# Two-layer decoder trunk on one core: norms by token tile, modulation biases added on GpSimd, a norm at the start of the program, level operands ahead of the take

## Chip, cores and metric

The kernel runs on one core of a Trainium2 chip. The metric is the device time of one execution, in microseconds (us), as the median of several runs. Engines are named as in the profile: PE is TensorE's matmul, PEld its weight load, DVE is VectorE, ACT is ScalarE, POOL is GpSimd and SP is SyncE. A q behind a name (SPq, ACTq, POOLq) means the engine's instruction queue, which also issues the DMA transfers.

## What is computed

Both layers do the same: a modulated RMS norm, a mixer of three head groups, a gated residual, a second modulated norm, a mixture of experts, a gated residual. All data is fp32, with 256 tokens of width 1024.

```python
for l in range(DEPTH):                       # DEPTH = 2
    mod = c_act @ ada_w[l] + ada_b[l]        # (1024) @ (1024, 6144) + bias
    sh_m, sc_m, g_m, sh_f, sc_f, g_f = split(mod, 6)
    h = rms_norm(x, norm_mix_w[l]) * (1 + sc_m) + sh_m
    mix = hybrid_mixer(h, ...)               # in projection, SSD, HGRN2, RG-LRU, out projection
    x = x + g_m * mix
    h = rms_norm(x, norm_ffn_w[l]) * (1 + sc_f) + sh_f
    x = x + g_f * moe_ffn(h, ...)            # router, 8 of 64 experts and a shared one
return rms_norm(x, final_norm_w)
```

In the RG-LRU group a gate r gives `log_a = -c*r*softplus(-lambda)`, `a = exp(log_a)` and the weight `sqrt(-expm1(2*log_a))` of the input. In the HGRN2 group the attention of a chunk is built up in levels: level i joins neighbouring blocks of 2^(i-1) tokens.

## The kernel before

Tokens lie on partitions in two tiles of 128 (TT = 2), or features lie on partitions in 8 chunks (KD = 8) of 256 columns. Every engine has a program of its own, written out by hand; each runs in order, and they meet only at semaphores. Nothing is scheduled by a planner: the order of the code is the order on the engine.

**Start.** SP loads the first part of the modulation weight, `ada_first`, in 8 transfers of 1 MB (L438), and then `w_in` units of 1 MB into a ring of six slots (L444). POOL issues the bias rows and two more 1 MB units `ada_w` (L765, L777). ACT's queue issues `c`, `x`, nine pieces of a table of constants (L481), then 34 transfers of small parameters for both layers (L496 to L503) and the masks. PE waits for all nine pieces of constants and then computes the first modulation pass (`ada_unit`, L1354 and L1364): per pass one matmul of `spread` with the bias rows (0/1 matrix, L1354) that starts the sum in bank pb2, then 8 units of four 32-row matmuls. ACT copies the sum to SBUF (L558), PE turns it into columns (`ada_cols`, L1372), DVE makes the two modulation vectors `modc` (L864, L865). DVE has waited for the parameters of both layers before that. Then it scales x by the norm (`normed`, L857, L859), PE transposes it (`turn`, L1389, 16 transposes), and DVE applies the modulation chunk by chunk to give `hT` (L943), and copies the turned parameters to `pcol` (L947). PE's projections (`project`, L1420 and L1426) need hT and pcol.

**Modulation in the gaps of the projections.** There are 8 passes in all (`ADA_PASSES`); the units of the seven later ones are put behind projections by a table of slots (`ADA_SLOTS`). POOL loads their weights into two buffers, each load once the unit two before it has been used.

**Levels.** After the projections come levels 0 to 7 and a cross term. DVE makes the exponent differences of level i+1 (`level_in`, L1095 and L1096), ACT takes their exponential (`decay`, L656), DVE merges the result of level i-1 from PSUM into `attn` (`take`, L1111) and then makes the operands of level i (`level_out`, L1104 and L1105). PE computes level i (L1672) from them. PE also needs the results of level i-2 taken, since two pairs of banks alternate. The RG-LRU work is set into this loop: `lru_weight` behind level 2 (L1121 to L1125, with a reciprocal of 128 x 1024 values), `lru_state` behind level 4. PE fills in units 0 to 3 of the output projection (`project_out`, L1684).

**End of the mixer.** PE runs projections 4 and 5, waits for the HGRN2 rows of `yT` (L1176), runs 6, then `ada_cols` and `ada_gates` (L1379) of the second half of the modulation, then 7. Only after the whole of 7 does DVE add the gated result to x (L1188, L1189, four halves), then copy the new gates (L1192). ACT squares both token tiles and takes one root (L701, L703); its queue issues the router's weights, `rw` (L698), before that. Norm, turn and modulation follow as above (L859, L1389, L1198), and then the router's logits (L1760).

**Experts.** PE goes through pairs of experts in steps of one shape (L1465, L1476, L1498, L1525, L1536), while SP streams the weights. At the end DVE adds the gated sum to x (L1323, L1327), and the second layer starts with `ada_cols` and the norm.

## Time and profile before

| | us |
|---|---|
| median of three runs | 1939.06 (1933.61 to 1942.01) |
| time of the profiled execution | 1938.49 |
| its span | 1936.6 |
| PE busy in it | 1797.0, 93% of the span |
| DVE busy | 555.1 |
| ACT busy | 382.5 |
| POOL busy | 56.0 |
| expert pairs, both layers | about 545 us each |

The span is what the rows measure. Around it lie 1.9 us, which a change of the program doesn't touch. PE's busy time is near the span, so a microsecond counts where PE waits for it or does it. The engine of a row is busy for its second number; what stands in brackets is how long it had been idle before, and what ended that.

### The profile page before, as it was taken

How to read it: one execution, taken by the hardware profiler on the slowest of the kernel's cores; microseconds unless marked ns; L12 is line 12 of the kernel's file. 1: busy time of each engine (PE TensorE's matmuls, PEld its weight loads, DVE VectorE, ACT ScalarE, POOL GpSimd, SP SyncE). 2: the span in 40 equal slices, each digit the busy share in tenths (PEclk: the TensorE clock that was granted, in tenths of full speed). 3: DMA queues.
4: the chain of work that ended last, by engine and by line, in shares of the span. 5: the costliest groups of instructions: out<-in, count | busy, mean ns of one | idle time of the engine just before them, and what ended most of it. 6: DMA issues, size and time to landing. Idle time of an engine off the chain costs nothing.

```text
span 1936.6 us, 24378 instructions
## 1 busy us (share of the span) xinstructions
PE 1797.0 (93%) x8818; PEld 1032.0 (53%) x8819; DVE 555.1 (29%) x1133; ACT 382.5 (20%) x695; POOL 56.0 (3%) x202
## 2 busy tenths in 40 slices
PE   2999997979999999999989999787999999999996
PEld 0667775444444444444457788444544444444443
DVE  0422167242211111111144115834221111111112
ACT  1013242011111111111121323401111111111111
POOL 0001000000110000000000000000011000000000
PEclk9999999889999999999989999897999999999998
DMA  9676731139999999999947543113899999999992
GB/s 360 199 279 244 254 109 44 65 115 361 409 408 410 408 394 389 389 391 392 365 138 259 198 152 131 44 44 114 308 407 409 409 409 398 388 391 390 393 390 79
DMA packets 185371, 553.52 MB, mean 286 GB/s; under 512 B 19920, under 2 KB 65976, under 8 KB 181200
## 3 DMA queue, kind: packets, MB, share of 16 engines
q1 hardware_dynamic: 170640, 506.64, 69.4%
q0 software_dynamic: 8064, 42.00, 5.5%
q10 hardware_dynamic: 6592, 3.86, 0.7%
q8 instruction: 49, 0.80, 0.2%
q14 instruction: 26, 0.21, 0.0%
HBM read 551.40 MB, written 1.05 MB: 285 GB/s over the span
## 4 chain that ended last, share of the span: by engine, by line
PE 84%; DVE 8%; issue 3%; ACT 2%; DMA 2%; ACTq 1%; DVEq 0%
PE pb L1465 25%; PE pb L1525 13%; PE pb L1426 9%; PE pb L1476 8%; PE pb L1536 7%; PE pb L1420 5%; PE pb L1684 3%; PE pb L1364 2%; PE pb L1442 1%; PE pb L1488 1%; DMA sel<-in_consts 1%; PE pb L1490 1%; PE pb L1498 1%; PE pb L1672 1%; DMA ada_w<-in_ada_w 1%
## 5 line engine op out<-in xcount | busy, mean ns | idle before, releaser
L1465 PE MATMUL pb<-ring,xe 128*64 128x512 f32 x1632 | 372.2, 598 | 0.0
L1525 PE MATMUL pb<-ring,hidT 128*64 128x512 f32 x1088 | 248.5, 597 | 7.0
L1426 PE MATMUL pb<-hT,ring 128*128 128x256 f32 x1024 | 228.9, 383 | 3.5 <-DVE pcol L947 3.5
L1426 PEld LDWEIGHTS pb<-hT,ring 128*128 128x128 f32 x1024 | 193.7, 191 | 43.6 <-issue 15.5
L1465 PEld LDWEIGHTS pb<-ring,xe 128*64 128x64 f32 x1632 | 108.2, 136 | 199.8 <-issue 199.3
L894 DVE SCALAR_TENSOR_TENSOR h<-sg,wslot,pb 128x256 f32<-128x256 f32 x68 | 32.7, 481 | 560.5 <-ACT sg L522 533.1
L1476 PE MATMUL pb<-pick,xthi 128*128 128x256 f32 x576 | 156.6, 305 | 1.7 <-issue 1.7
L522 ACT ACTIVATE sg<-pb 128x256 f32<-128x256 f32 x72 | 27.4, 384 | 655.7 <-PE pb L1465 632.0
L923 DVE TENSOR_TENSOR ylo<-pb,yhi 128x512 fp32r<-128x512 f32 x136 | 94.1, 692 | 204.2 <-ACT yhi L546 204.2
L1525 PEld LDWEIGHTS pb<-ring,hidT 128*64 128x64 f32 x1088 | 85.9, 136 | 123.6 <-issue 123.6
L1476 PE MATMUL pb<-pick,xtlo 128*128 128x256 f32 x576 | 142.7, 281 | 0.0
L1476 PEld LDWEIGHTS pb<-pick,xthi 128*128 128x128 f32 x576 | 108.7, 189 | 57.7 <-issue 57.7
L1684 PE MATMUL pb<-ring,yT 128*128 128x512 f32 x256 | 120.3, 625 | 7.7 <-DVE yT L1176 7.7
L546 ACT ACTIVATE yhi<-pb 128x512 fp32r<-128x512 f32 x136 | 81.2, 597 | 220.2 <-PE pb L1525 220.2
L1465 PE MATMUL pb<-ada_w,xe 128*64 128x512 f32 x544 | 124.2, 598 | 0.0
L1536 PE MATMUL pb<-yhi,put 128*128 128x512 f32 x272 | 114.2, 420 | 2.8 <-DVE ylo L923 2.8
L1476 PEld LDWEIGHTS pb<-pick,xtlo 128*128 128x128 f32 x576 | 109.2, 190 | 0.5 <-issue 0.5
L1536 PE MATMUL pb<-ylo,put 128*128 128x512 f32 x272 | 106.7, 392 | 0.0
L1420 PE MATMUL pb<-ring,hT 128*128 128x256 f32 (+1 forms) x448 | 92.4, 363 | 0.0
L1684 PEld LDWEIGHTS pb<-ring,yT 128*128 128x128 f32 x256 | 51.4, 204 | 70.8 <-issue 61.2
L1536 PEld LDWEIGHTS pb<-yhi,put 128*128 128x128 f32 x272 | 50.9, 187 | 67.4 <-issue 53.5
L1420 PEld LDWEIGHTS pb<-ring,hT 128*128 128x128 f32 x448 | 79.9, 191 | 11.2 <-issue 1.9
(312 smaller groups left out, 1520.7 us busy)
## 6 DMA issues: line engine op xcount, KB each, us to landing
ring<-in_exp_down SPq DMA_DIRECT2D x136, 1024.0 KB, 9.3
ring<-in_exp_gate SPq DMA_DIRECT2D x204, 512.0 KB, 7.4
ring<-in_exp_up SPq DMA_DIRECT2D x204, 512.0 KB, 9.1
ring<-in_w_in SPq DMA_DIRECT2D x44, 1024.0 KB, 6.1
ada_w<-in_ada_w POOLq DMA_DIRECT2D x40, 1024.0 KB, 7.4
ada_w<-in_exp_gate SPq DMA_DIRECT2D x68, 512.0 KB, 7.6
ada_w<-in_exp_up SPq DMA_DIRECT2D x68, 512.0 KB, 9.1
ring<-in_w_out SPq DMA_DIRECT2D x16, 1024.0 KB, 4.9
```

Source lines behind the costliest of these rows:

```text
L522: A(sg[:, side, :], pb[4 + side][:, 0:DE], ACT.Silu).then_inc(S["silu_g"], 1)
L546: A(yhi[:, 512 * half:512 * half + 512], pb[6 + half][:, :], ACT.Copy).then_inc(S["y_hi"], 1)
L894: V.scalar_tensor_tensor(h[:, 0, :], sg[:, 0, :], wslot[:, :], pb[4][:, DE:2 * DE], ALU.mult, ALU.mult).then_inc(S["h_ready"], 1)
L923: V.tensor_tensor(ylo[:, c], pb[6 + half][:, :], yhi[:, c].bitcast(fp32), ALU.subtract).then_inc(S["y_lo"], 1)
L1364: ins = M(pb[2][32 * g:32 * g + 32, :], cact[:, kk:kk + 1].broadcast_to([P, 32]), w[:, 512 * g:512 * g + 512], start=False, stop=ada_ends( ...
L1420: ins = M(bank[:, n * t:n * t + n], hT[:, k, P * t:P * t + P], ring_unit(u)[:, n * k:n * k + n], start=k == 0, stop=k == KD - 1)
L1426: ins = M(bank[:, T * c:T * c + T], w, hT[:, k, :], start=k == 0, stop=k == KD - 1)
L1465: ins = M(pb[4][rows, :], xe[:, q // 2, kk, cols], w[:, :, k, :], start=kk == 0, stop=kk == KD - 1)
L1476: ins = M(pb[6 + k // 2][:, T * (k % 2):T * (k % 2) + T], part[:, t, d:d + P], pick[:, which, t, :], start=t == 0 and part is xthi, stop=t ...
L1525: ins = M(pb[6 + half][rows, :], hidT[:, 0, P * hc + ROOM * side:P * hc + ROOM * side + ROOM], pair_slot(which, 4 + side)[:, c:c + 512], s ...
L1536: ins = M(pb[2 * t + half][:, :], put[:, P * t:P * t + P], part[:, 512 * half:512 * half + 512], start=False, stop=last and part is ylo)
L1684: ins = M(pb[2 * t + half][:, :], yT[:, k, chunk(t)], ring_unit(U_OUT + i)[:, c:c + 512], start=i == 0 and k2 == 0, stop=i == 7 and k2 == 1)
```

## The change

- **Start.** The constants come in one transfer into one tile (`consts`). ACT squares x as soon as it lands, tile by tile, before it issues the parameters; only layer 0's are waited for (layer 1's and the masks follow later). POOL holds its first `ada_w` loads until all of `ada_first` has landed. PE turns the normed x first, into banks 0, 1, 3 and 6, and then runs the first modulation pass. DVE adds its bias.
- **Bias rows.** The eight matmuls with `spread` go. For later passes POOL adds the bias (`bias_add`) behind the load of the second unit of the next pass.
- **Norms by token tile.** `rms`, `normed` and `turn` work on one tile at a time, and ACT applies the modulation to half of the chunks (`modulated`). Zeroing `bd` moves behind that.
- **Levels.** `level_out(i)` comes before `take(i-1)`. `lru_weight` uses a**2 + 1 in place of the reciprocal, with a Square on ACT, and stands one level later, as does `lru_state`.
- **End of the mixer.** `ada_gates` moves ahead of projection 6; the last projection runs tile by tile, and DVE starts on tile 0 when it is done. ACT copies the gates. The router's weights are issued behind both squares.
- **Between the layers.** The second layer's `ada_cols` and parameters come before the last scatter.

```diff
@@ ACT, start
-            cuts = [(ident, P), (tri, P), (neg, P), (ones, P), (lt8, 64), (iota, EXTRA), (spread, P), (sel4, 4), (sel2, 2)]
...
+            act.dma_start(consts[:, :], a["consts"]).then_inc(const_in, 16)
...
+            def rms(t, junk, done):
+
+                A(junk[:, t, :], x[:, t, :], ACT.Square, accum_out=ss[:, t:t + 1]).then_inc(done, 1)
+                act.wait_ge(done, 2 * t + 1)
+                A(ss[:, 2 + t:3 + t], ss[:, t:t + 1], ACT.Sqrt, scale=1.0 / D, bias=eps[:, :]).then_inc(done, 1)
+
+            def modulated(i, dst, banks, chunks, ready):
+
+                act.wait_ge(S["modc"], 2 * i + 2)
+                for b in (1, 3):
+                    act.wait_ge(chunks, b + 1)
...
-            for l in range(L):
-                small_params(l)
-            act.dma_start(masks[:, :, :], a["masks"].rearrange("p (l t) -> p l t", l=LEVELS)).then_inc(masks_in, 16)
@@ ACT, levels and second norm
                 for j in range(LRU_J):
                     A(lru_a[:, j, :], lru_r[:, j, :], ACT.Exp, scale=lruc[:, 3, j:j + 1]).then_inc(S["lru_tanh"], 1)
+                act.wait_ge(S["lru_tanh"], 2 * LRU_J)
+                A(lru_u, lru_a, ACT.Square).then_inc(S["lru_tanh"], 1)
                 decay(4)
+                decay(5)
                 act.wait_ge(S["lru_w"], 1)
                 A(lru_u, lru_u, ACT.Sqrt).then_inc(S["lru_sqrt"], 1)
-                decay(5)
+                decay(6)
...
-                act.wait_ge(S["x_mid"], 4)
+                for t in range(TT):
+                    act.wait_ge(S["x_mid"], 2 * t + 2)
+                    rms(t, xn2, S["ss_ffn"])
                 act.dma_start(rw[:, :, :], a["router_w"][l].rearrange("(p k) e -> p k e", p=P)).then_inc(S["router_in"], 16)
@@ POOL
+            def bias_add(n):
+
+                l, i, part = ADA_PASSES[n]
+                b = "AB".index(part)
+                rows = (ada_ffn if i else ada_mix)[:, b, :]
+                pool.wait_ge(bias_in[b], 16 * (n // 2 + 1))
+                pool.wait_ge(ada_rows, n + 1)
+                G.tensor_tensor(rows, rows, ada_bias[:, b, :], ALU.add).then_inc(ada_biased, 1)
...
             bias_load(0)
+            pool.wait_ge(first_in[-1], 32)
@@ DVE, first layer
+                if l == 0:
+                    for t in range(TT):
+                        normed(t, xn, S["ss_mix"], S["xn_ready"])
+                    params_now(0)
+                    dve.wait_ge(bias_in[0], 16)
+                    dve.wait_ge(ada_used, ADA_START)
+                    V.tensor_tensor(ada_mix[:, 0, :], pb[2][:, :], ada_bias[:, 0, :], ALU.add).then_inc(ada_rows, 1)
+                    modulation(0, pb[4])
@@ DVE, levels
-                    link(V.tensor_scalar(lru_u, lru_v, 1.0, None, ALU.add))
-                    link(V.reciprocal(lru_u, lru_u))
-                    V.scalar_tensor_tensor(flat(lru_u), flat(lru_v), 2.0, flat(lru_u), ALU.mult, ALU.mult).then_inc(S["lru_w"], 1)
+                    V.scalar_tensor_tensor(flat(lru_u), flat(lru_u), 1.0, flat(lru_v), ALU.add, ALU.mult).then_inc(S["lru_w"], 1)
...
+                    level_out(i)
                     take(i - 1)
-                    level_out(i)
-                    if i == 2:
+                    if i == 3:
                         lru_weight()
-                    if i == 4:
+                    if i == 5:
                         lru_state()
-                take(LEVELS - 1)
@@ PE
-                    M(pb[2][:, :], spread[:, :], ada_bias[:, b, :], start=True, stop=False, skip_group_check=True)
...
                 project_out(5)
+                pe.wait_ge(S["o_root"], 2)
+                pe.wait_ge(ada_biased, ada_pass(l, 1, "B") + 1)
+                ada_gates(ada_ffn, pb[6:8])
                 pe.wait_ge(S["yT_ready"], 9)
                 project_out(6)
                 ada_cols(ada_ffn, pb[5])
-                ada_gates(ada_ffn, pb[6:8])
-                project_out(7)
+                project_last(7)
```

On DVE, in the levels, before (the names: xdec holds the running sums, xh the exponent differences, xdt and y the two operands, z the merged attention; the first rows are those of levels 1 and 2):

```order
L1095 TENSOR_TENSOR xh<-xdec 128x256x2
L1096 TENSOR_TENSOR xh<-xdec 128x256x2
L1111 COPY_PREDICATED z<-masks,pb 128x512 x2
L1104 TENSOR_TENSOR xdt<-qkg,xh 128x512
L1105 TENSOR_TENSOR y<-qkg,xh 128x512
L1095 TENSOR_TENSOR xh<-xdec 128x128x4
L1096 TENSOR_TENSOR xh<-xdec 128x128x4
L1111 COPY_PREDICATED z<-masks,pb 128x512 x2
L1104 TENSOR_TENSOR xdt<-qkg,xh 128x256x2
L1105 TENSOR_TENSOR y<-qkg,xh 128x256x2
L1121 TENSOR_SCALAR hT<-xbcT 128x1024
L1122 RECIPROCAL hT<-hT 128x1024
```

The same place in the changed kernel:

```order
L1140 TENSOR_TENSOR xh<-xdec 128x256x2
L1141 TENSOR_TENSOR xh<-xdec 128x256x2
L1149 TENSOR_TENSOR xdt<-qkg,xh 128x512
L1150 TENSOR_TENSOR y<-qkg,xh 128x512
L1158 COPY_PREDICATED z<-masks,pb 128x512 x2
L1140 TENSOR_TENSOR xh<-xdec 128x128x4
L1141 TENSOR_TENSOR xh<-xdec 128x128x4
L1149 TENSOR_TENSOR xdt<-qkg,xh 128x256x2
L1150 TENSOR_TENSOR y<-qkg,xh 128x256x2
L1158 COPY_PREDICATED z<-masks,pb 128x512 x2
```

The operands now stand ahead of the merge, and the reciprocal is gone.

On PE at the start of the program, before, up to the first projection (sel, spread and ident are pieces of the constants):

```order
L1354 MATMUL pb<-ada_bias,spread 128x512
L1364 MATMUL pb<-ada_first,cact 32x512 x32
L1372 MATMUL pb<-sel,ada_mix 64x2 x16
L1552 MATMUL pb<-ident,prow_now 128x116
L1389 MATMUL pb<-ident,z 128x128 x16
L1426 MATMUL pb<-hT,ring 128x256 x16
```

And in the changed kernel:

```order
L1433 MATMUL pb<-consts,z 128x128 x16
L1402 MATMUL pb<-ada_first,cact 32x512 x32
L1417 MATMUL pb<-consts,prow_now 128x116
L1410 MATMUL pb<-consts,ada_mix 64x2 x16
L1470 MATMUL pb<-hT,ring 128x256 x16
```

The 16 transposes of the normed x went from last to first, and the bias matmul is gone.

On PE at the end of the mixer, from projection 5 to the router, in the changed kernel:

```order
L1728 MATMUL pb<-ring,yT 128x512 x8
L1423 MATMUL pb<-ada_ffn,consts 128x512 x2
L1728 MATMUL pb<-ring,yT 128x512 x8
L1410 MATMUL pb<-consts,ada_ffn 64x2 x16
L1739 MATMUL pb<-ring,yT 128x512 x8
L1433 MATMUL pb<-consts,xn 128x128 x16
L1819 MATMUL pb<-rw,h2T 128x64 x16
```

The two matmuls of `ada_gates` (L1423) stood between the 16 of `ada_cols` and the last projection, and now stand ahead of projection 6.

## Rows read from the trace of the kernel before

**Rows 1.** Windows: busy time by engine, then granted clock, DMA share, GB/s.

```profile
0.00:35.00 35.00, 0.23 (x1) 0.24 (x3) 0.33 (x4) 1.50 (x3) 4.02 (x10) 1.00 0.97 371
...
130.00:230.00 100.00, 99.68 (x554) 75.61 (x553) 17.27 (x23) 29.95 (x40) 9.76 (x16) 1.00 0.75 264
...
320.00:980.00 660.00, 633.13 (x3030) 314.86 (x3030) 155.07 (x345) 105.83 (x223) 12.71 (x74) 0.98 0.85 330
```

**Rows 2.** Timeline of the start: us, duration, engine, what, idle time before.

```profile
34.77 2.07 PE L1354 MATMUL pb<-ada_bias,spread 128*128 128x512 f32 x2 [34.77 <-DMA sel<-in_consts]
...
44.38 0.91 DVE L935 MEMSET bd<- 128x1024 f32 x1 [9.27 <-DMA pall<-in_router_bias]
...
45.91 2.09 PE L1372 MATMUL pb<-sel,ada_mix 128*64 128x2 f32 x32 [0.82 <-ACT ada_mix L558]
...
51.20 3.71 DVE L943 TENSOR_SCALAR hT<-pb,modc 128x256 f32<-128x256 f32 x8 [1.21 <-PE pb L1389]
...
55.30 8.83 PE L1426 MATMUL pb<-hT,ring 128*128 128x256 f32 x32 [1.88 <-DVE pcol L947]
```

**Rows 3.** DMA issues up to 60 us: KB each, median us to landing.

```profile
ada_w<-in_ada_w POOLq DMA_DIRECT2D x2, 1024.0 KB, 18.5
```

**Rows 4.** The tile ada_first: its eight transfers, first and last issue, time to landing.

```profile
L438 SPq DMA_DIRECT2D ada_first<-in_ada_w x8: 400/475/701, 0.8 to 4.6; - x8
...
DMA to landing us min/median/max: 5.2/18.9/28.0
```

**Rows 5.** Timeline of PE at a later bias row.

```profile
63.97 1.02 PE L1354 MATMUL pb<-ada_bias,spread 128*128 128x512 f32 x2
64.92 1.06 PE L1364 MATMUL pb<-ada_w,cact 128*32 128x512 f32 x8
```

**Rows 6.** Waits over the whole span: us in total, times, longest.

```profile
PE pb L1672 <- DVE y L1105: 23.9, 10, 2.6
PE pb L1716 <- DVE y L1164: 5.2, 2, 2.6
```

**Rows 7.** Timeline in the levels of layer 0.

```profile
287.43 1.06 ACT L656 ACTIVATE xh<-xh 128x1024 f32<-128x1024 f32 x1
...
290.10 3.78 PE L1672 MATMUL pb<-xdt,y 128*128 128x128 f32 x16 [2.60 <-DVE y L1105]
...
290.84 6.55 DVE L1122 RECIPROCAL hT<-hT 128x1024 f32<-128x1024 f32 x1
...
301.03 1.33 DVE L1111 COPY_PREDICATED z<-masks,pb 128x512 f32<-128x512 uint32 x2
```

**Rows 8.** Timeline of PE at the end of the mixer of layer 0.

```profile
357.37 7.03 PE L1684 MATMUL pb<-ring,yT 128*128 128x512 f32 x16
...
368.25 9.89 PE L1684 MATMUL pb<-ring,yT 128*128 128x512 f32 x16 [3.85 <-DVE yT L1176]
...
380.09 3.25 PE L1379 MATMUL pb<-ada_ffn,sel 128*128 128x512 f32 x4
...
383.14 7.50 PE L1684 MATMUL pb<-ring,yT 128*128 128x512 f32 x16
```

**Rows 9.** Timeline from the last projection to the logits, layer 0.

```profile
390.83 0.69 DVE L1188 TENSOR_TENSOR tmp<-pb,gates 128x512 f32<-128x512 f32 x1 [10.38 <-issue]
...
396.64 0.34 ACTq L698 DMA_DIRECT2D rw<-in_router_w  x1
...
397.03 1.06 ACT L701 ACTIVATE xn<-x 128x1024 f32<-128x1024 f32 x1 [38.19 <-DVE x L1189]
...
406.50 5.73 PE L1760 MATMUL pb<-rw,h2T 128*128 128x64 f32 x32 [1.63 <-DVE h2T L1198]
```

**Rows 10.** Last line on the tile rw: both transfers.

```profile
DMA to landing us min/median/max: 7.2/7.3/7.5
```

**Rows 11.** Timeline between the layers.

```profile
990.66 0.50 PE L1536 MATMUL pb<-yhi,put 128*128 128x512 f32 x1 [1.41 <-DVE ylo L923]
...
1006.63 8.66 PE L1426 MATMUL pb<-hT,ring 128*128 128x256 f32 x39 [1.58 <-DVE pcol L947]
```

More of the change, by code:

```diff
@@ L511, in block_weights @@
                         act.dma_start(bd[64 * b:64 * b + 64, i, :, 64 * b:64 * b + 64], w[b]).then_inc(S["bd_in"], 16)
-            def rms(l, src, done):
-                for t in range(TT):
-                    act.wait_ge(x_done, 4 * l + 2 * t + 2)
-                    A(sqj[:, t, :], src[:, t, :], ACT.Square, accum_out=ss[:, t:t + 1]).then_inc(done, 1)
-                act.wait_ge(done, TT)
-                A(ss[:, 2:4], ss[:, 0:2], ACT.Sqrt, scale=1.0 / D, bias=eps[:, :]).then_inc(done, 1)
+            def rms(t, junk, done):
[6 more added lines that the diff above has]
+                    act.wait_ge(chunks, b + 1)
+                    for kk in (2 * b, 2 * b + 1):
+                        A(dst[:, kk, :], banks[b][:, T * (kk % 2):T * (kk % 2) + T], ACT.Identity,
+                          scale=modc[:, i, 0, kk:kk + 1], bias=modc[:, i, 1, kk:kk + 1]).then_inc(ready, 1)
             def silu_gate(side):
@@ L759, in bias_load @@
                 l, i, part = ADA_PASSES[n]
[L760 to L761 removed]
+                if n == 2:
+                    pool.wait_ge(ada_rows, 1)
+                elif n > 2:
+                    pool.wait_ge(ada_biased, n - 1)
                 b, g = "AB".index(part), 6 * i
@@ L1383, in turn @@
             def turn(src, dst_banks, ready, done):
-                pe.wait_ge(ready, TT)
-                for kk in range(KD):
-                    for t in range(TT):
+                for t in range(TT):
+                    pe.wait_ge(ready, t + 1)
+                    for kk in range(KD):
                         c = T * (kk % 2) + P * t
                         ins = TR(dst_banks[kk // 2][:, c:c + P], src[:, t, kk::KD], ident[:, :])
-                    if kk % 2:
-                        ins.then_inc(done, 1)
+                        if t and kk % 2:
+                            ins.then_inc(done, 1)
             emptied = []
@@ L1684, in project_out, with project_last @@
                                 ins = M(pb[2 * t + half][:, :], yT[:, k, chunk(t)], ring_unit(U_OUT + i)[:, c:c + 512],
-                                        start=i == 0 and k2 == 0, stop=i == 7 and k2 == 1)
+                                        start=i == 0 and k2 == 0, stop=False)
                     ins.then_inc(pe_unit, 1)
+                def project_last(i):
+                    wait_unit(pe, l, U_OUT + i)
+                    for t in range(TT):
+                        for k2 in range(2):
+                            for half in range(2):
+                                c = 1024 * k2 + 512 * half
+                                ins = M(pb[2 * t + half][:, :], yT[:, 2 * OUT_ROWS[i] + k2, chunk(t)],
+                                        ring_unit(U_OUT + i)[:, c:c + 512], start=False, stop=k2 == 1)
+                        ins.then_inc(S["out_rows"], 1)
+                    pe.wait_ge(S["out_rows"], TT)
+                    pe.sem_inc(pe_unit, 1)
                 pe.wait_ge(S["k_ready"], 1)
```

218 lines of the change are left out of this document (117 added, 101 removed).

## The prediction

> **What bounds the kernel now.** I read the page first, then the windows by stage, the timeline of each stage that the diff touches, and the list of waits. PE is busy for 93% of the span, and in the projections it has no gap at all (99.68 of 100 us) [rows 1]. The expert stage, over half of the span, is PE's too, with DMA at 0.85 of its capacity, and the change leaves its steps alone. So what is to be had lies in four places where PE stands still, and in matmuls that go away. The places: the start, where nothing projects before 55.30 us; the levels, where PE waits for DVE 12 times; the end of the mixer, up to the logits; the turn of the layers. At the start DMA is the busy one, with a share of 0.97 at 371 GB/s, while PE does 0.23 us of work [rows 1]. The sum is made against the profiled execution's own time, 1938.5 us, 0.6 below the median of 1939.1.
>
> **The start.** Before, PE waits until 34.77 us for the last piece of the constants, and DVE until 44.38 for the parameters of both layers; turn and modulation follow in a row [rows 2]. The eight pieces of ada_first were issued by 4.6 us and the last took 28.0, so it landed at about 32.6 [rows 4]. In the new order three things must have come in. First, x and constants: one transfer early in ACT's queue, done well before ada_first. Norm and turn are then hidden under it. Second, ada_first: two 1 MB loads of POOL no longer share the DMA engines with it [rows 3]; 2.1 MB at 371 GB/s is 5.6 us, so it lands at about 27. The last unit's matmuls are done by 29. Third, layer 0's 17 parameter transfers, which ACT now issues behind its squares (about 15 to 24 us). Nothing shows their landing alone. The lower bound is issue plus a few us, 27. The upper one is that they get through no faster than before: 34 of them and a few others between ada_first's landing (32.6) and 44.4 are 11.8 us, so 17 are 5.9 after 27, which is 33; with POOL's two loads now coming in just there, 35. I take 31.5, nearer to the upper end, because the queue is full in just that stretch.
>
> Behind them stands a chain: two copies (0.4), DVE's bias add with its latencies (0.8), ada_cols (2.1 in the row [rows 2]; PE has hardly worked, so up to 4 at the lower clock; I take 3.0), modc (0.45), half of the eight modulations on DVE (half of 3.71, 1.9, while ACT does the others), and then what is now in front of pcol: the zeroing of bd (0.91), two casts (0.4), pcol and its latency (0.45). That is 8.3, and the first projection starts at about 40 in place of 55.3: **15.3 us** less. The bounds are 35.5 and 44, so 19 to 11. The first w_in unit must be in by then. It queues behind ada_first and shares with POOL's two loads: 1 MB and 2.1 MB from 27 on at 371 GB/s is 35.5, so it is covered with 4 us to spare.
>
> **Bias rows.** A bias matmul takes 0.95 us (63.97 to 64.92) [rows 5]. The first of the eight is in the start already. The other seven stand in the stage where PE never rests [rows 1], so all seven count: **6.6 us**. POOL's add of 128 x 512 elements can hold back the weight load queued behind it by a microsecond or so. PE then waits where two units follow each other with nothing to spare; that could cost up to 3 us in all.
>
> **Levels.** PE waits 23.9 us for L1105 in ten waits and 5.2 for L1164 in two, 14.55 per layer [rows 6]. Each of the longer waits is 2.6: a take of 1.33 and the two operands behind it [rows 7]. With the operands first, PE can start on them while DVE merges. But the second operand pair of the layer isn't held up by the take. It waits for ACT's exponential, 287.43 to 288.49, which sits behind the gates' sigmoids, and level 2 starts at 290.10 [rows 7]; that stays. So the first two waits of a layer (2.1 and 2.6) only change places. Of the four later ones (9.85) I followed DVE's new order through with the rows' durations. Level 3 finds its operands ready. lru_state (about 4.9 of DVE) is now behind the take of level 4, so DVE gets to it only when PE has done level 4, but level 5 and a projection of 7 us on PE cover it. Level 6 comes out just in time, level 7 waits 1.7 and the cross term 0.6. That leaves 2.3 and saves 7.5 per layer, **15 us**. The reciprocal of 6.55 [rows 7] is what makes this fit: without it gone DVE would be 6 us late at level 4. In itself it was hidden under projection 0. If DVE runs a few tenths per step behind, level 6 begins to wait; I allow 5 per layer for that.
>
> **Gates and the last projections.** PE idles 3.85 us before projection 6, for DVE's two reciprocals of 128 x 512, which the change leaves. ada_gates, 3.05 us from its start to that of projection 7 [rows 8], moves into that hole and takes some 1.9 there: **6.1 us** for both layers. Projection 6 took 9.89 and 7 took 7.50, against 7.03 for projection 5 [rows 8]; the hole had lowered the clock. With a hole of 1.9 in place of 3.85, which is shorter than the 2.6 us waits in the levels, I expect most of the 3.3 us back, two thirds of it: **4.4** for both layers, between 0 and 6.6.
>
> **From the last projection to the logits.** It takes 15.9 us per layer: from 390.64 to 406.50 [rows 8, 9]. DVE's additions to x are 5.8 of it. With tile 0 added under the second half of the projection, 3.1 are left; ACT squares tile 1 alone (1.06 and 0.2 for reading it out), the root takes 0.3, the scaling of one tile 1.0, and turn and modulation on two engines some 2.7. Norm and modulation would be through 8.7 us after the projection. But the router's weights are next late: rw was issued at 396.64 and its landing takes 7.2 to 7.5 us [rows 9, 10], 13.2 after the projection, hidden by 2.6. The change issues it behind the second square, at 4.4, only 1.6 earlier. So it lands at 11.7 and the logits start there, 4.1 earlier than before: **8.2 us** for both layers, not 14.4.
>
> The Trainium skill ("DMA: Bandwidth & Descriptors", section on queues, rings and completion order) says that an engine takes turns between the queues it has work for. By that rule 0.25 MB of rw against SP's six expert loads should be in well before they are, and the logits would start at 8.7; the sum would be 6 us better. The row of 7.2 to 7.5 us [rows 10] does not look like a transfer with a fair share; that result is a rival below.
>
> **Between the layers.** ada_cols and the parameters' turn (2.5 on PE) now stand before the last scatter, which had waited 1.41 us [rows 11]: they cost 1.2. The norm by tiles, DVE's shorter list ahead of it and the shared modulation give 2.9: **1.7 us** in all. The merged semaphores elsewhere cost nothing that I can see, since PE's work covers them.
>
> **Sum.** 15.3 + 6.6 + 15 + 6.1 + 4.4 + 8.2 + 1.7 = 57.3, and 1938.5 - 57.3 = **1881 us**.
>
> **Rivals.**
> *The router's weights land in time.* They get their share of the DMA engines and the norm's chain sets the logits: 3.1 us more per layer, 1875. For it: 0.25 MB is little. Against it: the row. Chance 0.12. The other way round, their landing is tied to the end of SP's expert loads, which does not move: they land at 13.2 as before, and only the 2.6 that hid them are won, 3 us less in all, 1884. Chance 0.10.
> *The start stays DMA-bound.* Parameters, POOL's loads and w_in all come in behind ada_first and the last of them at 38 or so; first projection at 46: 1887. For it: the DMA share of 0.97. Chance 0.13.
> *DVE becomes the bound of the levels.* The take still stands before the next differences, and lru_state lets level 6 and 7 wait: 5 us per layer go, 1891. Chance 0.12.
> *It does not do what it says.* The start and the levels both give nothing, as what was waited for is only followed by something as late: 30 us less, 1911. Against it: both holes are walked through above. Chance 0.03, a third of it with so little left that the result is within 0.5%.
> *Slower: the experts become DMA-bound.* The stage of 545 us has 34 pairs per layer, 16.0 us for 6.3 MB each, which is 393 GB/s; below that rate every pair gets longer. If the new places in SBUF or the shifted start of the stream took the rate to 361 GB/s, 68 pairs would each take 17.4 us, 1.4 longer: 1881 + 95 = 1976. The point is a rate of 393 GB/s. Against it: DMA is at 0.85 of its time there [rows 1] and its order is untouched. Chance 0.02.
>
> **How the numbers follow.** The forecast, 1881 within some 6 us, has 0.48. The range runs from 1866 (start at 37, clock back, router in time) to 1897 (start at 44, levels 5 us per layer worse, no clock back, POOL's adds in the way); it leaves out about 0.2. Half a percent, some 10 us, is about what a measurement of this kernel tells from no change. Faster by more than that 0.97, within it 0.01, slower 0.02.
>
> **What would show it.** The first projection at 40 us (37 to 44), and DVE's copy of the parameters just before 32. PE's rows of projections following each other with no bias matmul. In the levels, no wait of PE before levels 3 to 5 and about 2 us in all before 6, 7 and the cross term. ada_gates inside the hole before projection 6, and that projection at 7 rather than 9.9 us. PE's wait before the logits ended by the DMA of rw, not by DVE or ACT. Logits some 11.8 us after the last projection. The pairs at the same pace as before. The prediction is wrong if the first projection is not before 46 us, if the waits in the levels still add up to over 10 us per layer, or if a pair's time moves.

## The result, and the profile after

| | before | after |
|---|---|---|
| median | 1937.87 us (4 runs) | 1890.21 us (4 runs, 1887.94 to 1894.55) |
| time of the profiled execution | 1938.49 | 1887.94 |
| its span | 1936.6 | 1886.2 |
| PE busy in it | 1797.0 | 1785.8 |

The ratio is 0.9757, 95% interval 0.9729 to 0.9785: 47.7 us less in the medians, 50.4 us in the two spans. The forecast was 57.3 us less, 1881. The two traces, cut at the same instructions, show where it came from. The changed kernel was traced in the fastest of its four executions, 1887.94 us. Each number is the length of a stage of PE. E is the end of the last output projection.

```
stage, us                                before  after  gain | before  after  gain
                                         layer 0             | layer 1
start to first projection                 55.30  39.30  16.0
first projection to level 0              221.54 217.35   4.2 | 198.49 200.02  -1.5
level 0 to output projection 3            61.94  51.86  10.1 |  63.71  51.30  12.4
output projections 3 and 4                18.59  18.13   0.5 |  18.13  18.13   0.0
output projection 5 to E                  33.27  27.09   6.2 |  32.21  30.49   1.7
E to logits                               15.86  13.29   2.6 |  15.86  11.97   3.9
logits to shared gate-up                   8.63   9.99  -1.4 |   8.62  10.30  -1.7
gate-up to layer 1, or to the end        591.50 591.73  -0.2 | 592.95 595.25  -2.3
```

The start, in the timeline of the changed kernel (us, duration, engine, what, idle time before):

```profile
23.86 0.45 ACTq L498 DMA_DIRECT2D pall<-in_router_bias  x1
27.29 1.92 PE L1402 MATMUL pb<-ada_first,cact 128*32 128x512 f32 x16 [0.58 <-DMA ada_first<-in_ada_w]
32.27 0.23 DVE L900 COPY prow_now<-prow 116x128 f32<-116x128 f32 x1 [13.65 <-DMA pall<-in_router_bias]
33.41 2.09 PE L1410 MATMUL pb<-consts,ada_mix 128*64 128x2 f32 x32 [0.40 <-DVE ada_mix L979]
37.89 0.91 DVE L986 MEMSET bd<- 128x1024 f32 x1 [0.16 <-issue]
38.93 0.27 DVE L992 COPY pcol<-pb 128x116 f32<-128x116 f32 x1
39.30 2.04 PE L1470 MATMUL pb<-hT,ring 128*128 128x256 f32 x4 [3.80 <-DVE pcol L992]
```

These answer to [rows 2]. The last piece of ada_first is in at 27.3, the parameters at 32.3, and from there it is a chain of 7.0 us. The parameters are what ends the wait.

The waits of PE over the whole span (us in total, times, longest), where [rows 6] had 23.9 and 5.2 us:

```profile
PE pb L1716 <- DVE y L1150: 13.7, 6, 4.7
PE pb L1819 <- DMA rw<-in_router_w: 9.7, 2, 5.5
PE pb L1728 <- DVE yT L1221: 4.3, 2, 2.1
PE pb L1402 <- DMA ada_w<-in_ada_w: 1.8, 2, 1.5
PE pb L1773 <- DVE y L1208: 0.8, 2, 0.4
```

The levels' waits have halved, and the second row is new. The first and the last row make 14.5 us; the operands of level 2 still wait for ACT's exponential, and that is the longest of them:

```profile
262.95 2.05 PE L1716 MATMUL pb<-xdt,y 128*128 128x128 f32 x16 [0.90 <-DVE y L1150]
...
269.66 3.78 PE L1716 MATMUL pb<-xdt,y 128*128 128x128 f32 x16 [4.65 <-DVE y L1150]
...
280.63 1.95 PE L1716 MATMUL pb<-xdt,y 128*128 128x128 f32 x16
...
303.37 2.05 PE L1716 MATMUL pb<-xdt,y 128*128 128x128 f32 x16 [1.31 <-DVE y L1150]
```

The windows of that stage, PE alone (its length, busy time, granted clock, DMA share, GB/s), first before and then after:

```profile
276.84:338.78 61.94, 47.39 (x210) 0.90 0.14 51
1205.12:1268.83 63.71, 49.16 (x209) 0.87 0.14 50
```

```profile
256.65:308.51 51.86, 44.51 (x209) 0.93 0.18 61
1168.76:1220.06 51.30, 43.93 (x209) 0.97 0.19 62
```

Idle time, the length of a window less its busy time, fell from 14.55 to 7.4 us per layer, which is 14.4 in all. Another 8.1 us came off PE's own work, which is the same work, at a higher granted clock.

The end of the mixer on PE after, layer 0 and then layer 1 ([rows 8] show layer 0 before):

```profile
333.51 1.88 PE L1423 MATMUL pb<-ada_ffn,consts 128*128 128x512 f32 x4
337.52 7.13 PE L1728 MATMUL pb<-ring,yT 128*128 128x512 f32 x16 [2.13 <-DVE yT L1221]
344.58 2.09 PE L1410 MATMUL pb<-consts,ada_ffn 128*64 128x2 f32 x32
346.60 7.13 PE L1739 MATMUL pb<-ring,yT 128*128 128x512 f32 x16
```

```profile
1249.07 8.83 PE L1728 MATMUL pb<-ring,yT 128*128 128x512 f32 x16 [2.13 <-DVE yT L1221]
...
1257.83 2.09 PE L1410 MATMUL pb<-consts,ada_ffn 128*64 128x2 f32 x32
1259.85 8.83 PE L1739 MATMUL pb<-ring,yT 128*128 128x512 f32 x16
```

Layer 1 before, where projection 6 took 8.83 and projection 7 took 7.41:

```profile
1297.84 8.83 PE L1684 MATMUL pb<-ring,yT 128*128 128x512 f32 x16 [3.85 <-DVE yT L1176]
...
1308.62 3.35 PE L1379 MATMUL pb<-ada_ffn,sel 128*128 128x512 f32 x4
1311.76 7.41 PE L1684 MATMUL pb<-ring,yT 128*128 128x512 f32 x16
```

And the way to the logits in layer 0, the place of [rows 9]:

```profile
353.94 0.33 SPq L401 DMA_DIRECT2D ring<-in_exp_gate  x1
...
356.70 0.99 SPq L402 DMA_DIRECT2D ring<-in_exp_up  x1
...
357.93 0.34 ACTq L709 DMA_DIRECT2D rw<-in_router_w  x1
...
361.01 1.93 ACT L520 ACTIVATE h2T<-pb,modc 128x256 f32<-128x256 f32 x4 [1.61 <-PE pb L1433]
...
367.02 7.09 PE L1819 MATMUL pb<-rw,h2T 128*128 128x64 f32 x32 [5.52 <-DMA rw<-in_router_w]
```

The modulated rows are ready at 362.9 (E+9.2). Six loads of SP were issued ahead of rw, which takes 9.0 us to land, and 7.7 in layer 1. The logits themselves take 7.09 us where they took 5.73 before [rows 9]. The windows of the two (length, busy time, granted clock, DMA share, GB/s), before with all engines and after with PE alone:

```profile
406.50:412.03 5.53, 5.53 (x33) 5.53 (x33) 0.00 (x0) 0.00 (x0) 0.00 (x0) 0.63 0.00 0
```

```profile
367.02:373.90 6.88, 6.88 (x32) 0.50 0.01 4
```

PE has no gap in either. The granted clock is 0.50, the lower of its two levels (1.2 and 2.4 GHz) all the way, in place of 0.63, which is part of the time at either.

### The profile page after: what moved, and what is told of

Same layout as the page of the kernel before. It is cut to its first block, busy times and chain, and to the rows that moved or that the text cites. A ratio compares the mean times of both kernels' runs of the same rounds, so it can differ in the third digit from the quotient of the medians.

```text
span 1886.2 us, 24386 instructions
## 1 busy us (share of the span) xinstructions
PE 1785.8 (95%) x8802; PEld 1027.9 (54%) x8803; DVE 530.9 (28%) x1114; ACT 395.0 (21%) x720; POOL 64.6 (3%) x209
## 4 chain that ended last, share of the span: by engine, by line
PE 87%; DVE 6%; DMA 3%; ACT 2%; issue 1%; ACTq 0%; DVEq 0%
PE pb L1509 26%; PE pb L1569 13%; PE pb L1470 9%; PE pb L1520 8%; PE pb L1580 7%; PE pb L1464 5%; PE pb L1728 4%; PE pb L1402 2%; PE pb L1486 1%; PE pb L1532 1%; PE pb L1534 1%; PE pb L1542 1%; DMA ada_w<-in_ada_w 1%; DMA rw<-in_router_w 1%; PE pb L1556 1%
## 5 line engine op out<-in xcount | busy, mean ns | idle before, releaser
L1728 PE MATMUL pb<-ring,yT 128*128 128x512 f32 x224 | 101.2, 606 | 4.3 <-DVE yT L1221 4.3
L1464 PE MATMUL pb<-ring,hT 128*128 128x256 f32 (+1 forms) x448 | 93.1, 364 | 0.0
L1464 PEld LDWEIGHTS pb<-ring,hT 128*128 128x128 f32 x448 | 80.6, 193 | 11.2 <-issue 1.9
L941 DVE COPY xe<-pb 128x512 f32<-128x512 f32 x72 | 49.8, 691 | 122.8 <-PE pb L1520 122.8
```

The source lines that it names most:

```text
L941: V.tensor_copy(xe[:, which, 4 * half + 2:4 * half + 4, :], pb[7][:, :].rearrange("p (k s) -> p k s", k=2)).then_inc(S["xe_second"], 1)
L1464: ins = M(bank[:, n * t:n * t + n], hT[:, k, P * t:P * t + P], ring_unit(u)[:, n * k:n * k + n], start=k == 0, stop=k == KD - 1)
L1728: ins = M(pb[2 * t + half][:, :], yT[:, k, chunk(t)], ring_unit(U_OUT + i)[:, c:c + 512], start=i == 0 and k2 == 0, stop=False)
```

## The experiments

All runs but one are edits of the changed kernel. Medians are given with the ratio to runs of the kernel before on the same chip, whose medians lay between 1940.0 and 1942.7. The intervals are up to 0.3% to either side, so an effect of a few us is read from the stages of the trace, cut as above, and the total only has to agree.

### The router's weights earlier

```diff
@@ ACT, behind the roots of the HGRN2 rows
+                act.dma_start(rw[:, :, :], a["router_w"][l].rearrange("(p k) e -> p k e", p=P)).then_inc(S["router_in"], 16)
                 for t in range(TT):
                     act.wait_ge(S["x_mid"], 2 * t + 2)
                     rms(t, xn2, S["ss_ffn"])
-                act.dma_start(rw[:, :, :], a["router_w"][l].rearrange("(p k) e -> p k e", p=P)).then_inc(S["router_in"], 16)
```

> The changed kernel, but ACT issues the router's weights right behind its roots of the HGRN2 rows, some 20 us ahead of the end E of the last projection, in place of behind both squares of the second norm (E+4.2). Theory: in the changed kernel the logits (E+13.3 and E+12.0) wait for nothing but that transfer, and the norm's chain is done by about E+9.2. Then the wait before the logits ends on DVE or ACT (the modulated h2T), the logits start at about E+9.3 in both layers, and the kernel is about 7 us faster than the changed one (4.0 and 2.7): about 1883 us. Rival: something else in the chain (the copies of the gates on ACT, or ACT's half of the modulation) is as late as the transfer, and less than 2 us come.

Measured: 1882.70 us, ratio 0.9698 (0.9671 to 0.9724). The transfer landed 4.3 us after its issue, and the wait ends on ACT:

```profile
366.43 7.06 PE L1819 MATMUL pb<-rw,h2T 128*128 128x64 f32 x32 [1.71 <-ACT h2T L520]
```

The logits start at E+9.5 and E+9.2, 3.8 and 2.8 us earlier. The theory holds: in the changed kernel they wait for that transfer alone. The 3.8 is more than usual. In the eight variants below that leave the transfer where it was, the logits start between E+11.8 and E+12.5 in 14 cases of 16, and at E+13.0 in the other two, both in layer 0. The logits still take 7.06 us, so their slowness does not come from the wait for rw, which is 1.71 us of idle time here and was 5.52.

In the next run the same transfer moves by one square only.

```diff
                 for t in range(TT):
                     act.wait_ge(S["x_mid"], 2 * t + 2)
                     rms(t, xn2, S["ss_ffn"])
+                    if t == 0:
+                        act.dma_start(rw[:, :, :], a["router_w"][l].rearrange("(p k) e -> p k e", p=P)).then_inc(S["router_in"], 16)
```

> The changed kernel, but ACT issues the router's weights behind the square and root of token tile 0 in place of behind tile 1's, about 1.6 to 2 us earlier. Theory A: the transfer takes a time of its own of 8 to 9 us from its issue, so it lands 1.6 to 2 us earlier and the logits of both layers start that much earlier, in all 3 to 4 us. Theory B (the rival of the prediction): its landing is tied to the end of the expert loads that SP has queued by then, which does not move; it lands at E+13 and E+12 as before, takes 1.6 to 2 us longer from its issue, and the time is that of the changed kernel.

Measured: 1883.52 us, ratio 0.9713 (0.9686 to 0.9740). Logits at E+9.5 and E+9.2 again. The queues in layer 0, and the transfer's landing in both layers:

```profile
353.93 0.33 SPq L401 DMA_DIRECT2D ring<-in_exp_gate  x1
354.52 0.34 ACTq L710 DMA_DIRECT2D rw<-in_router_w  x1
354.71 0.33 SPq L402 DMA_DIRECT2D ring<-in_exp_up  x1
```

```profile
DMA to landing us min/median/max: 4.2/5.2/6.3
```

Both theories fall. The transfer has no fixed time of its own, since it was issued 3.4 us earlier, counted from E, in both layers, and landed 8.2 and 4.9 us earlier; and it isn't tied to the end of SP's loads. What its time from issue to landing goes with is how many of SP's six loads were issued ahead of it: none, 4.3 us; one, 4.2 (layer 0); two, 6.3 (layer 1); all six, 7.7 and 9.0.

The packets of the two queues show where the time goes (q1 is SP's queue, q10 is ACT's; packets, MB, share of the 16 engines). In layer 0 of the changed kernel rw is issued at 357.93. The first window is 357.93 to 362.00, the second 362.00 to 366.60:

```profile
q1 hardware_dynamic: 300, 1.09, 91.2%
```

```profile
q1 hardware_dynamic: 331, 1.19, 70.3%
q10 hardware_dynamic: 144, 0.26, 15.2%
```

So for 4.1 us none of rw's packets moves, and then they move beside SP's, taking 4.3 us. With rw issued early, its first packet came 2.5 us behind the issue and all were through 1.5 us later. Behind all six loads both parts are longer. Why the first packet comes later no run shows.

The same edit in the kernel before:

> The kernel before, but ACT issues the router's weights behind its roots of the HGRN2 rows in place of behind the additions to x. Theory of the prediction: there the landing was hidden by 2.6 us under norm, turn and modulation, so it is worth nothing: the logits start 15.9 us after the last projection as before and the time is within noise of 1938. Rival: the transfer, or its issue on ACT ahead of the squares, did hold the chain up, and the logits come 0.5 us or more earlier per layer.

Measured: 1944.79 us, ratio 1.0014 (1.0000 to 1.0028). The logits come at E+15.47 in both layers in place of 15.86: 0.4 us, the 0.34 that ACT no longer spends on the issue ahead of its squares. So the landing was hidden before the change, as the prediction said, and became the bound only through it.

### The levels

```diff
-                    level_out(i)
                     take(i - 1)
+                    level_out(i)
...
+                take(LEVELS - 1)
                 dve.wait_ge(S["lev_exp"], LEVELS)
...
-                take(LEVELS - 1)
```

> The changed kernel, but DVE merges the result of level i-1 before it makes the operands of level i, as before the change; all else stays, the missing reciprocal and the later places of the RG-LRU steps too. Theory: the order is what brought the levels' gain (10.1 and 12.4 us from level 0 to the end of the third output projection). Without it each of six levels waits 1.3 us and more again and the stretch gets 7 to 11 us per layer longer: 1905 to 1912 us in all. Rival: most of the gain came from the reciprocal that is gone and from moving the RG-LRU steps, and taking first costs less than 4 us per layer: under 1898.

Measured: 1907.24 us, ratio 0.9824 (0.9795 to 0.9852). From level 0 to output projection 3 it takes 63.4 and 60.3 us, against 51.9 and 51.3: 20.5 us more. PE idles 12.5 and 13.3 us in the two stages, 11.1 more than with the operands first. The other 9.4 are PE's own work at a lower clock:

```profile
258.92:322.29 63.37, 50.89 (x210) 0.84 0.14 50
1186.43:1246.77 60.34, 47.00 (x209) 0.92 0.16 53
```

The order is what brought the gain; the missing reciprocal and the later RG-LRU steps alone bring 2 of its 22.5 us (63.4 and 60.3 against 61.9 and 63.7).

```diff
@@ DVE, lru_weight (and without ACT's square)
-                    V.scalar_tensor_tensor(flat(lru_u), flat(lru_u), 1.0, flat(lru_v), ALU.add, ALU.mult).then_inc(S["lru_w"], 1)
+                    link(V.tensor_scalar(lru_u, lru_v, 1.0, None, ALU.add))
+                    link(V.reciprocal(lru_u, lru_u))
+                    V.scalar_tensor_tensor(flat(lru_u), flat(lru_v), 2.0, flat(lru_u), ALU.mult, ALU.mult).then_inc(S["lru_w"], 1)
```

> The changed kernel, but the RG-LRU weight is made as before the change, with DVE's addition (1 x 128 x 1024), its reciprocal of 6.55 us and a multiplication, and without ACT's square; the new order of the levels and the new places of the RG-LRU steps stay. Theory of the prediction: with operands ahead of the take DVE has no 7 us left over in the levels, so PE waits about 6 us more per layer from level 0 to the third output projection (51.9 and 51.3 us in the changed kernel, 57 to 58 here): some 12 us slower than the changed kernel, 1902. Rival: the level after it (5) and the output projections cover the reciprocal, as project_out(0) covered it before the change, and at most 2 us per layer are lost: under 1895.

Measured: 1891.57 us, ratio 0.9740 (0.9721 to 0.9760). The stage takes 51.3 us in both layers, no more than without the reciprocal, and the rival holds. The timeline shows the cover:

```profile
277.91 6.55 DVE L1167 RECIPROCAL hT<-hT 128x1024 f32<-128x1024 f32 x1
...
284.66 7.03 PE L1728 MATMUL pb<-ring,yT 128*128 128x512 f32 x16
...
288.71 0.68 DVE L1148 TENSOR_TENSOR y<-qkg,xh 128x512 f32<-128x512 f32 x1
...
291.53 3.73 PE L1716 MATMUL pb<-xdt,y 128*128 128x128 f32 x32
```

Level 3 had its operands before the reciprocal began, and PE went through projection 0, level 3 and projection 1 meanwhile. DVE had the operands of level 4 ready at 289.4, 2.1 us before PE came to it.

### The start

```diff
@@ POOL
-            pool.wait_ge(first_in[-1], 32)
```

> The changed kernel, but POOL issues its first loads of ada_w at once in place of waiting for ada_first. Theory: those 2 MB share the DMA engines with ada_first again, which lands at about 32 to 33 in place of 27.2, and the last of layer 0's parameters, behind it in the engines, at about 34 to 37 in place of 32.2; the first projection starts 2 to 5 us later than 39.3. Rival: what bounds the start is only how long ACT's queue of 17 small transfers takes from 23.9 (its last issue) on, not the bytes of ada_first, and the first projection starts within 1 us of 39.3.

Measured: 1892.76 us, ratio 0.9746 (0.9730 to 0.9763). The parameters are in at 36.1 and the first projection starts at 43.1, 3.8 us later. Holding POOL back is worth that much.

```diff
@@ ACT, layer 0
+                    small_params(0)
                 act.wait_ge(mix_clear, l + 1)
                 for t in range(TT):
                     rms(t, sqj, S["ss_mix"])
-                    small_params(0)
```

> The changed kernel, but ACT issues layer 0's 17 parameter transfers ahead of its squares of x, from about 6 us on in place of from 17.4 on. Theory: they land with or ahead of ada_first; DVE then waits for the modulation's matmuls (done at 29.2) in place of the parameters (32.3), and the first projection starts at about 36.3 in place of 39.3: 3 us faster in all. Rival: the queue fills up, as it did before the change where ACT stood 8.9 us at one issue, the squares come late, and the parameters land no earlier since they stand behind the same bytes of ada_first: within 1 us of 39.3, or later.

Measured: 1888.65 us, ratio 0.9725 (0.9706 to 0.9744). Issued 11.3 us earlier, the parameters were in only 0.9 earlier, and the first projection starts at 38.4:

```profile
12.55 0.47 ACTq L498 DMA_DIRECT2D pall<-in_router_bias  x1
...
31.39 0.23 DVE L900 COPY prow_now<-prow 116x128 f32<-116x128 f32 x1 [12.71 <-DMA pall<-in_router_bias]
```

The theory falls, and the rival has the time right. Some 120 KB in small transfers take 18.8 us from the last issue while SP's queue holds ada_first and w_in. Next, w_in was taken out of the way. (The expectation below speaks of five units of w_in queued by then; the trace has two, issued at 5.0 and 5.7, and the third at 24.3.)

```diff
@@ SP, with the parameters ahead of the squares
+            sp.wait_ge(params_in, 16 * 17)
             for l in range(L):
                 for i, c in enumerate(W_COLS):
```

> The changed kernel with the parameters ahead of the squares (as in the run before that did so), and SP now waits for all 17 of layer 0 before it issues the first w_in load. With the parameters ahead alone they were issued 11.3 us earlier and landed 0.9 earlier (18.8 us after the last issue). Theory: they stand behind the loads that SP has queued by then, ada_first and five units of w_in. With w_in not yet queued they land by 27 with ada_first, DVE waits only for the modulation's matmuls, the copy of the parameters comes at 29.5 or before, and the first projection at about 36.5, if the first unit of w_in (1 MB, issued behind the parameters) is in by then; if it is not, PE's wait ends on that load. Rival: 17 transfers of many small packets take their 15 us and more whatever stands beside them; then the parameters land at 31 again, w_in starts there, and the first projection waits for w_in until 36 to 38 or later, with the ring short of units behind it: slower than the changed kernel by some us.

Measured: 1889.82 us, ratio 0.9728 (0.9702 to 0.9754).

```profile
28.32 0.23 DVE L901 COPY prow_now<-prow 116x128 f32<-116x128 f32 x1 [9.75 <-DMA pall<-in_router_bias]
...
35.76 0.27 DVE L993 COPY pcol<-pb 128x116 f32<-128x116 f32 x1
...
40.54 4.75 PE L1471 MATMUL pb<-hT,ring 128*128 128x256 f32 x14 [8.19 <-DMA ring<-in_w_in]
```

The parameters land at 28.3, so it was w_in that held them, and hT and pcol are ready at 36.0. But the first unit of w_in, issued at 28.3, takes until 40.5. The wait has only changed its cause.

### Between the layers, and the gates

```diff
@@ PE, end of layer 0
+                    scatter(PAIRS - 1 + 2 * n, last=True)
                     ada_cols(ada_mix, pb[4])
...
                     params_turn()
-                scatter(PAIRS - 1 + 2 * n, last=True)
```

> The changed kernel, but PE does the last scatter of layer 0 ahead of ada_cols and the turn of the parameters, as before the change. Theory: in the changed kernel the 2.5 us of those two in front of the scatter cost more than the wait of 1.4 us that they fill, and they leave the scatter at the lower clock (0.43 us from one matmul to the next against 0.23). Behind the scatter they lie under DVE's gated sums and ACT's squares. So layer 1's first projection starts about 2.5 us earlier, counted from the last down projection (18.5 in place of 20.9 us). Rival: the wait before ada_cols only comes later, in front of the vectors modc that DVE makes from them, and nothing is gained (within 0.5 us).

Measured: 1890.57 us, ratio 0.9750 (0.9723 to 0.9777). From the last down projection to layer 1's first projection it takes 18.55 us, against 20.94 in the changed kernel's trace and 20.0 to 20.2 in five others of its order, where the scatter ran at full clock (21.04 before the change). Theory right: the two steps in front of the scatter cost 1.5 us, and 0.9 more where the clock is low; the total can't show it.

```diff
@@ PE, end of the mixer
-                ada_gates(ada_ffn, pb[6:8])
                 pe.wait_ge(S["yT_ready"], 9)
                 project_out(6)
                 ada_cols(ada_ffn, pb[5])
+                ada_gates(ada_ffn, pb[6:8])
                 project_last(7)
```

> The changed kernel, but PE makes the gates (two matmuls) behind ada_cols again in place of ahead of projection 6. Theory: the hole before projection 6 is 3.8 to 4.0 us again, in place of 2.1 with 1.9 of gates in it, the gates take 1.9 to 3.1 elsewhere, and the projections behind the hole run at the lower clock in both layers. From the start of projection 5 to the end of 7 it takes 32 to 33 us in both layers (27.1 in layer 0 and 30.5 in layer 1 of the changed kernel): 7 us slower in all, 1897. Rival: the clock there does not depend on this hole; then only the gates' own 1.9 us per layer come on top, 4 us in all, and one layer keeps projections of 7.1 us.

Measured: 1895.15 us, ratio 0.9758 (0.9741 to 0.9774). The stage from projection 5 to E takes 33.4 and 32.4 us, where the changed kernel has 27.1 and 30.5: 8.2 us for the gates' place with the hole (4.05 in place of 2.13 in layer 0) and the clock behind it. The theory holds in this stage. But the rival has a part too. Over all traces with the hole of 2.1 the stage is 27.1 or 30.5 us (once 28.8), in either layer, so the hole alone doesn't set the clock.

### One matmul more per pass, and the four edits together

```diff
@@ PE, ada_unit
+                if k == 0 and n:
+                    M(pb[2][:, :], ones[:, :], consts[:, 0:512], start=True, stop=True, skip_group_check=True)
```

> The changed kernel with one matmul of 128 x 512 more at the start of each of the seven later modulation passes (its result is overwritten), as the bias matmul stood there before the change; nothing else moves. Theory of the prediction: PE never rests there, so each costs its 0.95 us: from the first projection to level 0 it takes 1.9 us more in layer 1 (two of them; 201.9 in place of 200.0), 4.8 more in layer 0 (five; 217.4 to 221.0 in the changed kernel's runs, so 222 to 226), 6.6 us in all, about 1897. Rival: the extra work falls into time in which PE runs at the lower clock or waits for its weights anyway, and layer 1 shows less than 1 us more; or the granted clock changes with it, and layer 1 shows over 3 us either way.

Measured: 1896.14 us, ratio 0.9764 (0.9738 to 0.9790), 5.9 us above the changed kernel in the medians, but only 0.0007 in the ratio, so the total doesn't tell it. The rows and stages do: two of these matmuls stand 0.96 us apart. From the first projection to level 0 layer 1 takes 203.44 us. The changed kernel and its variants took 200.0 (eight traces), 201.45 (two) and 198.2 (one) there, so the difference is 3.4 or 2.0, according to the clock that a run had; 1.9 was expected. In layer 0 it takes 224.2, 3.1 to 6.8 more. The price is confirmed, and the clock can hide it. The matmul put back does not bring back the clock of before in layer 1 (see the bias rows below).

```diff
@@ SP, beside the three edits above (router behind the roots, scatter first, parameters first)
                                  w_in[l, :, :, c:c + n]).then_inc(full[slot_of(U_W + i)], 16)
+                    if l == 0 and i == 0:
+                        sp.wait_ge(params_in, 16 * 17)
```

> The changed kernel with four edits at once: the router's weights issued behind the HGRN2 roots (measured alone: logits at E+9.5 and E+9.2, 7 us), the last scatter ahead of ada_cols (alone: 2 us between the layers), the parameters ahead of the squares, and SP issues only the first unit of w_in ahead of the parameters' landing and the other units behind it. Theory: at the start the parameters stand behind ada_first and one unit only and land at 29 to 30.5; that unit is in before 36, so the first projection starts at 36.5 to 38 in place of 39.3, with the next units (issued at about 30, needed from 47 on) in time. Sum: 7 + 2 + 2 = 11 us, 1879 us. Rival: the later w_in units come too late behind POOL's loads and the second projection waits for DMA (its wait would be seen in the timeline), which takes the 2 us at the start back or more; then 1881 or above.

Measured: 1880.06 us (5 runs, 1877.16 to 1881.38), ratio 0.9685 (0.9664 to 0.9706), which lies wholly below that of the changed kernel. First projection at 37.6, parameters at 30.6, no wait for w_in; logits at E+9.5 and E+8.9; 18.5 us between the layers. It is the fastest version run, 10 us ahead of the changed one in the medians.

## Why the prediction came out as it did

The time lies within the range and on the right side, 9 us above the forecast. Four terms were too large (bias rows, clock, router, between the layers) and one, the levels, too small by 7.5 us. That the levels gave more than their mechanism was luck: without it the time would have been about 1898, just past the end of the range, 1897.

**The start** (15.3): right, 16.0. The parameters were the last, at 32.3 (31.5 forecast), the chain 7.0 us (8.3 forecast), and the two differences partly cancel. Of the chain, `ada_cols` was priced at 3.0 for a lower clock; it took 2.09, as in every trace here, also between the two projections of 8.83 us. The run without POOL's wait confirms the part of the hold, and those with the parameters moved show what the bounds left open: w_in is in front of them.

**Bias rows** (6.6): the price was right, by the run that adds one matmul per pass. The traces show 4.2 in layer 0 and a loss of 1.5 in layer 1, 2.7 in all. The 4.2 is at the upper end: layer 0's stage took 217.4 to 221.0 in the traces of the changed kernel and its variants without the added matmul, against 221.5 and 222.0 in the two with the order before. In layer 1 the granted clock fell in the narrow projection of the time steps (L1464), where the trace before kept it. This goes with the change: that projection, the modulation unit behind it and the next projection together take 11.7 us in the two traces with the order before, and 13.3 or 14.9 in 11 of the 12 with the changed order, the one with the added matmul among them. No run shows why. Windows after, and of the four edits together at the same three instructions, where it did not fall (busy times of PE, PEld, DVE, ACT and POOL, clock, DMA share, GB/s):

```profile
1018.00:1025.00 7.00, 7.00 (x27) 4.67 (x27) 4.13 (x20) 3.94 (x9) 0.53 (x1) 0.53 0.88 305
```

```profile
1014.00:1021.00 7.00, 7.00 (x42) 5.57 (x42) 4.23 (x20) 3.97 (x9) 0.53 (x1) 1.00 0.93 321
```

**Levels** (15): the mechanism was right and the waits saved are 14.4. In layer 0 the first two waits came to 5.6 (4.7 forecast) and the later ones to 1.7 (2.3). The stage gave 22.5, since the term put PE's own work at no change: at the higher granted clock it was 8.1 us shorter. One reason in it was wrong: "without it gone DVE would be 6 us late at level 4". The reciprocal is covered, with 2.1 us to spare.

**Gates and clock** (6.1 + 4.4): 7.9 in the traces. The gates' term was right: the time from their start to that of projection 7, which went, was 3.05 us in layer 0 and 3.14 in layer 1. The clock's term measured 1.7 in place of 4.4. Layer 0's two projections got 3.1 shorter, 9.89 and 7.50 to 7.13 each. Layer 1's got 1.4 longer: projection 6 stayed at 8.83, and projection 7 went from 7.41 to 8.83. The step that failed is "I expect most of the 3.3 us back": it took layer 0's loss for both layers, and behind the same hole of 2.1 us and with the same instructions both projections run at 7.13 in one layer and at 8.83 in the other.

**Router** (8.2): this step failed. It took the landing from the rows of before (7.2 to 7.5 us from issue, so E+11.7). It came at E+13.2 and E+11.9, 6.5 us earlier for the logits in both layers together. From the logits to the shared gate-up it then takes 3.1 us more, since PE's work there runs at a lower clock (the logits 7.09 us in place of 5.73), so that 3.4 us of 8.2 are left. That second part, which the sum put at nothing, is the larger miss: in most variants the transfer lands near the forecast, at E+12, and in all of them the logits take 7.1. Before, the transfer was issued 3.2 us behind SP's last load, and now 1.2 behind it, which fits a longer landing but was not varied by itself. The rival that has it tied to SP's loads gave the right time for layer 0, but not the reason. Why the clock is lower in the logits stays open.

The Trainium skill ("DMA: Bandwidth & Descriptors", section on queues, rings and completion order) says that a DMA engine serves its queues in turns, packet by packet. The trace agrees once rw's packets move: 144 of them beside 331 of SP's in 4.6 us. But by the rule alone the place among SP's issues would matter little, as the prediction worked out, and the 4.1 us before the first packet and the landings of 4.2 and 6.3 us against 7.7 and 9.0 do not agree with that.

**Between the layers** (1.7): 0.1 in the trace, 1.0 at full clock. The step "they cost 1.2" failed: with the two steps put back behind the scatter, layer 1 starts 1.5 to 2.4 us earlier, so they cost 1.5, and 2.4 where the clock was low.

**What was not forecast:** from gate-up to the last pair of layer 1 the changed kernel took 2.2 us longer (572.7 against 570.4), with the order of the steps untouched. No run settles it. Layer 0's stretch took 570.5 and 572.1 in the two traces with the order before, so 1.7 us of difference come without any change there.

## What to carry to other kernels

Issue a small transfer that somebody will wait for ahead of the bulk loads of another queue, not by the time at which its data are needed: an issue 3.4 us earlier, ahead of four or five of SP's six loads, was worth 6.6 us here. For the parameters, an issue 11.3 us earlier was worth 0.9 us beside SP's w_in loads and 3.9 without them, though then w_in itself came late. When PE's waits are shortened, its granted clock changes too, and not always for the better: it rose in the levels (8.1 us), and in the logits it fell from 0.63 to 0.50. So give PE's work behind a changed wait a price at either clock. And after removing a wait, ask which step was hidden by less than what is taken away: rw had 2.6 us of cover, and 6.7 were removed.

## What was not expected of the hardware

- A transfer of 0.25 MB took 4.2 to 4.3 us with none or one of SP's six 0.5 MB loads issued ahead of it, 6.3 with two, 7.6 to 9.0 with six in the traces of the changed kernel and its variants. Behind the six its first packet moved 3.5 to 4.8 us after the issue, and with none 2.4 to 2.6.
- The granted clock fell to half for some 6 us in a stretch in which PE was busy throughout (7.00 of 7.00 us, clock 0.53), at narrow matmuls in layer 1. It did not fall there in the trace before, nor in that of the four edits together (1.00 in the same place).
- With the same hole of 2.1 us in front, the two last projections took 7.13 us each in one layer and 8.83 in the other.
- `ada_cols`, 32 matmuls of two columns, took 2.09 us in every trace, at either clock of its neighbours.
